# Query norm weights and the first convolution tap moved from VectorE to ScalarE in a hybrid attention and convolution layer

## The diff under test

The query norm weights are no longer multiplied in by VectorE: `norm` multiplies only k by its weights (128x384), and the copies of the transposed queries on ScalarE get the weights as a scale for each partition, from a tile `gq` of one column. The copies of the keys stay as they were. Tap 0 of each block becomes a scaled copy with bias on ScalarE (`first_tap`), in round 0 of window 0 and in round 2 of the others, after the round's sigmoids and copies; it has the waits that VectorE's tap 0 had. In TAPS the first entry of each pair is still dealt but is now nothing for VectorE. The lists of pairs 1 to 3 are changed, that of pair 0 is not.

```diff
-        gqk = sb("gqk", [P, 2 * P], c=qctx)
+        gk, gq = sb("gk", [P, P], c=qctx), sb("gq", [P, 1], c=qctx)
...
-                for x, name in enumerate(("q_norm_g", "k_norm_g")):
-                    for hd in range(2):
-                        sp.dma_start(gqk[:, P * x + DH * hd:P * x + DH * hd + DH],
-                                     a[name][0:1, :].to_broadcast([P, DH])).then_inc(g_in2, 16)
+                for hd in range(2):
+                    rows = slice(DH * hd, DH * hd + DH)
+                    sp.dma_start(gk[:, rows], a["k_norm_g"][0:1, :].to_broadcast([P, DH])).then_inc(g_in2, 16)
+                    sp.dma_start(gq[rows, :], a["q_norm_g"].rearrange("a d -> d a")).then_inc(g_in2, 16)
...
                          [[3, 2, 1, 1, 3, 2, 2, 2, 3, 2, 0, 0, 0, 0, 1, 3, 6],
-                          [0, 3, 3, 1, 3, 3, 2, 2, 2, 2, 1, 0, 0, 0, 1, 3, 5],
-                          [0, 3, 3, 2, 3, 2, 3, 2, 2, 2, 0, 0, 0, 0, 1, 3, 5],
-                          [0, 3, 3, 3, 3, 3, 2, 2, 3, 1, 3, 3, 2, 0, 0, 0, 0]])
+                          [0, 0, 3, 3, 3, 3, 3, 2, 3, 2, 1, 0, 0, 0, 1, 3, 4],
+                          [0, 0, 3, 3, 3, 3, 3, 3, 2, 2, 0, 0, 0, 0, 1, 3, 5],
+                          [0, 0, 3, 3, 3, 3, 3, 3, 3, 2, 3, 3, 2, 0, 0, 0, 0]])
...
+                def first_tap(p):
+                    act.wait_ge(a_ev, 3 * p + 3)
+                    if p:
+                        act.wait_ge(c_out, 32 * p)
+                    act.wait_ge(u_state, 3 * p + 1)
+                    act.activation(c_sb[:, :], u[:, p % 2, 0:COUT], ACT.Identity, bias=prm[:, PRM_DWB + p:PRM_DWB + p + 1],
+                                   scale=dww[:, p, 0:1]).then_inc(tap_done, 1)
...
-                            ins = act.activation(qs[r, QB * hd:QB * hd + QB], b[r, P - DEC:P], ACT.Copy)
+                            ins = act.activation(qs[r, QB * hd:QB * hd + QB], b[r, P - DEC:P], ACT.Copy, scale=gq[r, :])
...
+                            ins = act.activation(qT[:, t0:t0 + n_], b[:, b0:b0 + n_], ACT.Copy, scale=gq[:, :])
...
                     for r in range(NR):
                         attention(p, r)
+                        if r == (2 if p else 0):
+                            first_tap(p)
...
                 def tap(p, k):
                     if k == 0:
-                        dve.wait_ge(a_ev, 3 * p + 3)
-                        dve.wait_ge(u_state, 3 * p + 1)
-                        if later(p):
-                            dve.wait_ge(c_out, 32 * p)
+                        return
...
-                    y = stage[:, t0:t0 + 3, 0:2 * P]
-                    dve.tensor_tensor(y, y, gqk[:, :].unsqueeze(1).to_broadcast([P, 3, 2 * P]), ALU.mult).then_inc(norm_done, 1)
+                    y = stage[:, t0:t0 + 3, P:2 * P]
+                    dve.tensor_tensor(y, y, gk[:, :].unsqueeze(1).to_broadcast([P, 3, P]), ALU.mult).then_inc(norm_done, 1)
```

More of the change, by code:

```diff
@@ L672, in qk_evac @@
                             r = slice(DH * hd, DH * hd + DH)
-                            ins = act.activation(qs[r, QB * hd:QB * hd + QB], b[r, P - DEC:P], ACT.Copy)
+                            ins = act.activation(qs[r, QB * hd:QB * hd + QB], b[r, P - DEC:P], ACT.Copy, scale=gq[r, :])
                     else:
                         t0, b0, n_ = (512 * j, 0, 512) if j < 2 else (SEQ, P - DEC, DEC)
-                        ins = act.activation((kT if n < 3 else qT)[:, t0:t0 + n_], b[:, b0:b0 + n_], ACT.Copy)
+                        if n < 3:
+                            ins = act.activation(kT[:, t0:t0 + n_], b[:, b0:b0 + n_], ACT.Copy)
+                        else:
+                            if p == 0:
+                                act.wait_ge(g_in2, 64)
+                            ins = act.activation(qT[:, t0:t0 + n_], b[:, b0:b0 + n_], ACT.Copy, scale=gq[:, :])
                     ins.then_inc(act_ev, 1)
@@ L770, in last_window @@
                         attention(3, r)
+                        if r == 2:
+                            first_tap(3)
                         if r in (0, 1):
@@ L826, in tap @@
                     if k == 0:
-                        dve.wait_ge(a_ev, 3 * p + 3)
-                        dve.wait_ge(u_state, 3 * p + 1)
-                        if later(p):
-                            dve.wait_ge(c_out, 32 * p)
+                        return
                     x = u[:, ds(p % 2, 1), k:k + COUT].rearrange("p a t -> p (a t)")
                     w = dww[:, ds(p, 1), k:k + 1].rearrange("p a t -> p (a t)")
-                    if k == 0:
-                        dve.tensor_scalar(c_sb[:, :], x, w, prm[:, ds(PRM_DWB + p, 1)], ALU.mult, ALU.add).then_inc(tap_done, 1)
-                    else:
-                        dve.wait_ge(tap_done, CW * p + k)
-                        dve.scalar_tensor_tensor(out=c_sb[:, :], in0=x, scalar=w, in1=c_sb[:, :], op0=ALU.mult,
-                                                 op1=ALU.add).then_inc(tap_done, 1)
+                    dve.wait_ge(tap_done, CW * p + k)
+                    dve.scalar_tensor_tensor(out=c_sb[:, :], in0=x, scalar=w, in1=c_sb[:, :], op0=ALU.mult,
+                                             op1=ALU.add).then_inc(tap_done, 1)
                 def norm(p, third):
```

## The computation

```python
h = rmsnorm(x, norm1_g)
q, k, v, glu_a, glu_b, g_attn, g_conv = split(h @ w_in + b_in)
q = rmsnorm(q.reshape(b, t, 8, 64), q_norm_g)      # q_norm_g, k_norm_g: 64 weights
k = rmsnorm(k.reshape(b, t, 8, 64), k_norm_g)      # k is also an output, q is not
a = attend(q, k, v) @ w_attn_out                   # stick-breaking weights from sigmoids
u = glu_a * sigmoid(glu_b)
c = causal_dwconv(u, conv_buf, dw_w, dw_b)         # width 31, 512 channels
c = silu(layernorm(c, cn_g, cn_b)) @ w_conv_out + b_conv_out
x = x + (sigmoid(g_attn) * a + sigmoid(g_conv) * c) @ w_out
x = x + conv_ffn(rmsnorm(x, norm2_g))
```

## The kernel as it stood

| | |
|---|---|
| median of 3 runs | 1693.46 us (1689.44 to 1693.58) |
| profiled execution | 1692.75 us, its span 1691.0 us |
| TensorE (PE) busy | 1634.0 us, 97% of the span |
| VectorE (DVE) busy | 1152.3 us, 68% |
| ScalarE (ACT) busy | 609.3 us, 36% |
| mean granted TensorE clock | 0.993 of full speed |

### Its profile

One profiled execution on the slowest core, in us unless ns is written; L12 is line 12 of the kernel. 1 busy time (PEld: TensorE's weight loads), 2 busy tenths in 40 slices (PEclk: granted clock), 3 DMA queues, 4 the chain that ended last, 5 costly groups with the idle time before them and its releaser, 6 DMA issues. The chain is left out here.

```text
span 1691.0 us, 26563 instructions
## 1 busy us (share of the span) xinstructions
PE 1634.0 (97%) x9718; PEld 1509.2 (89%) x9718; DVE 1152.3 (68%) x1660; ACT 609.3 (36%) x1541; POOL 104.1 (6%) x80
## 2 busy tenths in 40 slices
PE   7999998998999999999999999999999999999998
PEld 6987887886987999999989999999999999999996
DVE  5579789798797233455567676676766667676677
ACT  5546446446445244211144231312314123131224
POOL 0000000000000123233321000000000000000000
PEclk9999999999999999999999999999999999999999
DMA  6320220400422522633222110211102012020102
GB/s 189 89 75 19 76 77 20 127 26 20 122 78 75 180 81 87 237 103 103 71 70 68 46 50 25 62 37 46 54 25 62 25 50 62 25 62 14 60 13 109
DMA packets 145799, 119.16 MB, mean 70 GB/s; under 512 B 6747, under 2 KB 130111, under 8 KB 145720
## 3 DMA queue, kind: packets, MB, share of 16 engines
q1 hardware_dynamic: 145720, 118.09, 22.7%
HBM read 95.57 MB, written 22.50 MB: 70 GB/s over the span
## 5 line engine op out<-in xcount | busy, mean ns | idle before, releaser
L1696 PE MATMUL bank<-h2hi,whi 128*128 128x364 f32 (+1 forms) x1056 | 347.6, 329 | 2.3 <-PEq L1702 2.3
L1696 PE MATMUL bank<-h2hi,wlo 128*128 128x364 f32 (+1 forms) x1056 | 347.6, 329 | 0.0
L1696 PE MATMUL bank<-h2lo,whi 128*128 128x364 f32 (+1 forms) x1056 | 347.6, 329 | 0.0
L1473 DVE TENSOR_TENSOR x<-bank,x 128x512 f32<-128x512 f32 x240 | 160.5, 688 | 150.0 <-PE bank L1463 145.4
L1463 PE MATMUL bank<-whi,mlh 128*128 128x512 f32 x608 | 218.2, 390 | 2.2 <-PEq L1483 1.2
L1696 PEld LDWEIGHTS bank<-h2hi,whi 128*128 128x128 f32 x1056 | 199.0, 188 | 2.8 <-issue 2.4
L1696 PEld LDWEIGHTS bank<-h2lo,whi 128*128 128x128 f32 x1056 | 199.0, 188 | 0.4
L1696 PEld LDWEIGHTS bank<-h2hi,wlo 128*128 128x128 f32 x1056 | 199.0, 188 | 0.0
L837 DVE SCALAR_TENSOR_TENSOR c_sb<-u,dww,c_sb 128x1118 f32<-128x1118 f32 x120 | 165.8, 1382 | 2.7
L1463 PEld LDWEIGHTS bank<-whi,mlh 128*128 128x128 f32 x608 | 114.1, 188 | 26.1 <-issue 3.0
L1463 PE MATMUL bank<-w5hi,mlh 128*128 128x512 f32 x352 | 137.0, 389 | 0.0
(11 more groups left out here) (222 smaller groups left out, 3256.7 us busy)
## 6 DMA issues: line engine op xcount, KB each, us to landing
wraw<-in_w_up SPq DMA_DIRECT2D x88, 256.0 KB, 3.2
wraw<-in_w_in SPq DMA_DIRECT2D x30, 512.0 KB, 4.9
wraw<-in_w_down SPq DMA_DIRECT2D x44, 256.0 KB, 2.8
scr_gate<-gst SPq DMA_DIRECT2D x11, 544.0 KB, 4.4
gch<-scr_gate SPq DMA_DIRECT2D x16, 364.0 KB, 3.9
xt<-in_x_prompt SPq DMA_DIRECT2D x8, 512.0 KB, 5.2
kpast<-in_cache_sb_k SPq DMA_DIRECT2D x16, 256.0 KB, 5.4
wraw<-in_w_out SPq DMA_DIRECT2D x16, 256.0 KB, 2.9
```

The costliest lines, as they stand in the source:

```text
L1473: dve.tensor_tensor(y, bank[banks[d % len(banks)]][:, :], y, ALU.add).then_inc(down_ev, 1)
L1696: mm = pe.matmul(bank[(3 * tau + c) % 4][:, 0:c1_ - c0], w[:, ws], x[:, k, c0:c1_], start=(k == 0 and n == 0), stop=(k == KT - 1 and n == 2))
```

## Forecast, written ahead of the run

VectorE bounds rounds 2 to 10; its reaching tile 8 in round 9 sets the end of windows 1 and 2. Terms 2.2 + 1.4 + 2.1 = +5.7 us gave 1698.5 to 1699.2, stated 1699.0 us, range 1688.5 to 1702.5.

## Measured

About level: a run takes 0.28% more time than it did.

The changed kernel takes 1695.81 us as a median of 11 runs (1692.59 to 1700.10); the kernel before, run beside it, 1690.16 us (1688.15 to 1694.07, 11 runs). The ratio is 1.0028, with a 95% interval of 1.0018 to 1.0037: about 4.7 us slower (the two medians lie 5.65 us apart), where the sum said 5.7. That lies just inside the 0.3% that the text took for no change, and the interval reaches over it. Against zero the kernel is slower; by the prediction's own bound it can't be told from unchanged. The kernel before came out 3 us lower than in the three runs that the prediction started from, so the forecast of 1699.0 is high by 3.2 us, which is that shift of the starting point.

What follows compares the result with a forecast made beforehand.

Steps and rivals of the forecast that it cites:

- the sum: Whole kernel: pairs 1, 2 and 3 add 2.2 + 1.4 + 2.1 = +5.7 us.
- The chain: Pairs 1 and 2: TensorE's past-key transposes follow tile 8's evacuation by a fixed 12.1 us, set by ScalarE's work.
- Pair 1, +2.2: Window 1: three more VectorE taps before tile 8 cost 4.2 us; round 2 starting earlier gains 2.0; net +2.2.
- Pair 2, +1.4: Window 2: two more VectorE taps before tile 8 cost 2.8 us; round 2 starting earlier gains 1.4; net +1.4.
- Pair 3, +2.1: Window 3: two more taps in rounds 2 to 9 cost 2.8 us, no gain, TensorE's slack some 0.7; net +2.1.
- The edits that were counted at nothing: Shorter norm multiplications (4.8 us), pair 0's first tap and ScalarE's hidden 1.3 us tap: no effect on the time.
- the room in round 1 is worth what it looks like: Faster rival, chance 0.15: VectorE's relief removes four TensorE evacuation waits at L208, 5.2 us, giving 1688.3.
- nothing changes: No-change rival, chance 0.15: lateness absorbed behind tile 8, only pair 3 or nothing remains, 1693.5 to 1695.6 us.
- the clock falls once more: Part of the slower-still rival, chance 0.10: pair 1's longer wait brings another low-clock stretch, 1 to 2 us, 1700 to 1701.
- The chances: Whole kernel: forecast mechanism 0.60, a third of it within 0.3%; outcomes slower 0.50, same 0.33, faster 0.17.

Runs made afterwards that it cites:

- e1: Changed kernel with only the query weights moved to ScalarE's copies; tap 0 and tap lists as before: 1692.42 us, ratio 1.0003 to the kernel before.
- e5: Changed kernel with two or three taps per pair moved from rounds 4 to 9 into rounds 13 to 16, pairs 1 to 3: 1687.18 us, ratio 0.9979.
- e9: Changed kernel with the old tap lists and ScalarE's first tap last in round 1 of windows 1 to 3: 1692.69 us, ratio 1.0001.
- e2: Changed kernel with both norm weights left on VectorE (128x768), only the first tap and new lists kept: 1696.34 us, ratio 1.0029.
- e4: Changed kernel with its new lists, but tap 0 kept on VectorE, in round 2 of windows 1 to 3: 1701.07 us, ratio 1.0060.
- e7: e6 with ScalarE's root and its two table loads also moved from round 10 to round 11: 1692.87 us, ratio 1.0016.
- e10: Changed kernel with the second weight split in round 11 and new tap lists for all pairs, more taps behind tile 8: 1677.32 us, ratio 0.9919.
- e11: The kernel before, without the change, given only the tap lists and later weight split of e10: 1684.69 us, ratio 0.9959.
- e3: Changed kernel with the old tap lists and ScalarE's first tap placed in round 1 of windows 1 to 3: 1694.31 us, ratio 1.0020.
- e6: Changed kernel with ScalarE's second weight split moved from round 10 to round 11: 1691.65 us, ratio 1.0006.
- e8: e7 with the tap lists of e5: 1686.88 us, ratio 0.9976.
- e12: e10 with the old tap list in window 0: 1678.36 us, ratio 0.9925.

## Looking back

### Why the prediction was right, step by step

**The chain.** Right. Tile 8 later by d makes the past keys later by d: in pair 1 the interval is 12.12 to 12.14 us before, after and in e1 to e5 and e9, while tile 8 moves from 65.14 to 68.85 us. In pair 2 it is 12.12 to 12.14 too, but 12.31 to 12.56 after, in e2 and in e4, where TensorE waited 2.6 us for an evacuation. ScalarE's work sets it, as the text had it, with little to spare: e7 shows VectorE's own chain, 11.4 us long and from the same start. That didn't matter for the forecast, since both begin at the same place.

**Pair 1, +2.2.** Measured 2.20 (tile 8 +2.28). Gain 1.99 at the start of round 2 against 2.0, loss of three taps against 4.2. The steps between were slightly misread: the evacuations of rounds 4 to 6 come 0.56 us ahead of before (the text had 0.9 and 0.6), and VectorE is behind, by 0.86 us, from round 7 on and not from round 8.

**Pair 2, +1.4.** Tile 8 +1.39, as worked out, but the window only +0.69. Gain 1.44 at the start of round 2 against 1.4. Two things had been left out. TensorE's wait of 2.60 us for an evacuation, and the low clock behind it, lengthen the interval by 0.44, for which the text had no term; and the part behind the past keys is 1.14 us shorter. That fits the clock: in slices of 2 us, before lost 3.4 us of full speed between 400 and 408, nearly all of it behind the past keys (401.09); after lost 1.7 between 386 and 390, ahead of them, and 1.7 between 406 and 412.

These 0.7 us are missing from the sum; window 0, counted at nothing, is 0.28 us longer, and the span came out 5.2 us longer where the sum said 5.7.

**Pair 3, +2.1.** Measured 2.24. Gain 0 in round 2: right (14.32 against 14.31 us). The scans of round 10 begin 2.84 us later in the window (73.68 against 70.84), two taps as counted, and the past keys 2.18 us later, so TensorE's slack was 0.66 us. The text's 0.7 for it stood in no row that it named; it holds.

**The edits that were counted at nothing.** The norm: 558 ns a piece against the forecast 0.56 us, worth nothing (e1, e2). The first tap of pair 0: window 0's tile 8 moved by 0.02 us, so nothing as well. The other first taps were inside the sum's count; by themselves they are worth 0.9 us a window (e4). ScalarE's tap: 1.36 us where 1.3 was taken, hidden, with 2.10 us to spare in pair 1 where the text left 0.8: before, ScalarE had a second wait in that round, 1.06 us for the evacuation at 221.84, and the tap lies mostly in that. No table load came with it: it starts at 221.42, with no gap behind the copy before it, and the next load of the window is the one at 278.86, with the root. By this the statement of the Trainium skill ("ScalarE: Activation LUTs", section on table sets) that identity is in every set agrees with the trace. The section on what a table load costs in the same page of the Trainium skill says that each per-partition pointer operand adds about 93 ns to an activation. The copy of the queries went from 598 to 687 ns with one, so the trace agrees.

**The rivals.** That the room in round 1 is worth what it looks like fell on the number it was tied to: the weights of round 2 start 2.0 us earlier and not 4.2, and not earlier at all in pair 3. TensorE's waits at L208 didn't go, they moved and grew. Beside the four of 5.2 us before had a fifth, at 382.30 in pair 2, which the text passed over: 6.2 us in all; after has six of 8.5 us. By the waits over the whole span (total us, times, longest), before and then after:

```profile
PE bank L942 <- DVE stage L208: 1.0, 1, 1.0
...
PE bank L234 <- DVE stage L208: 4.7, 4, 1.2
PE bank L953 <- DVE stage L208: 3.8, 2, 2.6
```

The rule of the Trainium skill on offloading from a saturated VectorE ("Perfetto Trace Analysis", on optimizing Scalar/DVE operations) is borne out by e4 and by e10 against e11, 0.9 us a window and about 7 us in all. What lost the time was the dealing that came with it. That nothing changes: the kernel's measured difference is so near to the bound of 0.3% that this outcome is met in size, but not by its mechanism, as the lateness of tile 8 arrived in full. That the clock falls once more: its condition held in pair 1, the wait before the scores of round 11 grew from 0.87 to 2.15 us, but the profiled executions before and after lost the same between 90 and 556 us, 8.5 us. That the sum came out to a few tenths owes something to luck: the losses by the clock move by steps of 1.7 us from one execution to the next.

**The chances.** Those of the outcomes don't quite follow from those of the rivals: with a third of 0.60 counted as no change, that outcome gets 0.35 and not 0.33, and faster 0.15 and not 0.17.

### What to carry to other kernels

Taking work from a full engine pays by where it is taken and where the rest then lies: find the instruction whose lateness the end inherits (here the last evacuation), count the engine's work ahead of it before and after, subtract only what its inputs let it start earlier, and deal everything that can wait behind it. An instruction that is moved to another engine takes its wait along: look at what is queued behind it there (e3 lost 2.0 us to a wait that had been harmless). When a serial chain behind such a point is shortened, look first for the second chain beside it and for what the moved work will stand in front of; here VectorE's chain was 0.7 us shorter than ScalarE's, and 2.6 us of table loads, moved a round later, were worth nothing.

### What the runs showed of the hardware

The clock of TensorE is worth as much in this kernel as an edit of some microseconds, and differs between executions of the same program. Rows of after, with the clock third from the end, answers to the earlier trace rows:

```profile
164.00:166.00 2.00, 0.72 (x4) 0.72 (x5) 1.97 (x3) 1.72 (x4) 0.00 (x0) 0.68 0.06 17
166.00:168.00 2.00, 1.85 (x6) 1.06 (x5) 1.97 (x3) 0.60 (x1) 0.00 (x0) 0.50 0.93 273
...
288.00:290.00 2.00, 2.00 (x13) 1.31 (x14) 1.97 (x3) 0.00 (x0) 0.00 (x0) 0.50 0.62 177
...
386.00:388.00 2.00, 1.91 (x8) 1.94 (x9) 1.97 (x3) 1.04 (x8) 0.00 (x0) 0.65 0.00 0
388.00:390.00 2.00, 2.00 (x9) 1.92 (x8) 1.97 (x3) 0.00 (x0) 0.00 (x0) 0.50 0.00 0
```

It falls to the lower of its two levels (0.50, 1.2 GHz) around TensorE's waits: here at the 2.68 us that end at 165.28, after the 2.69 us that end at 285.79, and after the 2.60 us that end at 386.09. If one adds, over all slices of 2 us from 90 to 556 us, the part of full speed that is missing, the profiled executions lost 8.5 us (before, after, e3, e9), 6.8 (e1, e4, e7), 5.1 (e2, e5, e6, e11), 3.4 (e8), 1.7 (e12) and 0 (e10): whole multiples of 1.7 us. The part of windows 0 to 2 behind the past keys, nearly the same work of TensorE in all of these kernels, took from 37.2 to 41.1 us. It sorts by the clock. Leaving out e7 and e8, where round 12 waits for the moved table loads, it took 37.2 to 38.3 us where nothing was lost in it, 38.5 to 39.5 where 1.7 us of full speed were, and 40.0 to 40.4 where 3.0 to 3.4 were. So each loss of 1.7 us costs about 1.3 us there. The scatter of some 5 us between runs of one kernel is of the size of such losses. The profiled execution of e10 is below full clock in none of these slices; before lost 8.5 us in them, beside the 7.0 us that e10's parts behind the past keys are shorter.

What decides is not settled. TensorE's wait before the past keys is 1.72 to 1.97 us in e10's profile and 1.74 to 1.79 in e11's, and e11 lost 1.7 us behind two of these waits, and 1.7 more behind a wait of 2.10 us for an evacuation, ended at 349.30. Outside the windows before has one more such stretch, from 902 to 906 us, that after hasn't, and yet its part behind window 3 is only 0.1 us longer: in this pair of executions no cost of that stretch is seen.
